# Two output tiles multiplied side by side, k-tile by k-tile, at the start of two projections

**Profile.** How to read it: one execution, slowest core, us unless ns; L and a number is a source line. 1 busy time by engine, 2 the same in 40 slices (tenths; PEclk the granted TensorE clock), 3 DMA queues, 4 the chain that set the end, 5 groups by cost and what they waited for, 6 DMA issues and landing times.

```text
span 760.6 us, 16965 instructions; the slowest of 8 cores (749.6 to 760.6 us)
## 1 busy us (share of the span) xinstructions
PE 715.7 (94%) x5422; PEld 681.1 (90%) x5422; DVE 472.4 (62%) x1000; ACT 400.3 (53%) x874; POOL 360.3 (47%) x355
## 2 busy tenths in 40 slices
PE   3687999999999799999989999999999999999995
PEld 3687999999988789999989889999999979999995
DVE  3578976431458667557854677556877657555555
ACT  4587664443545527655655475655754544344332
POOL 1035356656043344235350464244555659887772
PEclk9789999999999979999999999999999999999998
DMA  8996356655331794744442713433456628787760
GB/s 231 307 277 200 134 170 190 192 195 179 106 111 14 81 168 86 156 76 128 133 136 64 159 58 106 145 80 115 139 190 254 202 107 298 255 277 271 254 225 28
DMA packets 37782, 123.59 MB, mean 162 GB/s; under 512 B 4476, under 2 KB 8752, under 8 KB 37696
## 3 DMA queue, kind: packets, MB, share of 16 engines
q1 hardware_dynamic: 37504, 122.40, 54.5%
q0 software_dynamic: 128, 0.08, 0.0%
q10 hardware_dynamic: 64, 0.03, 0.0%
HBM read 121.94 MB, written 0.56 MB: 161 GB/s over the span
## 4 chain that ended last, share of the span: by engine, by line
PE 73%; DVE 8%; DMA 6%; issue 5%; ACT 5%; POOL 2%; ACTq 0%; DVEq 0%; SPq 0%; POOLq 0%
PE ps L570 19%; PE ps L572 19%; PE ps L571 19%; PE ps L901 5%; DMA w_raw<-in_wts 3%; DMA a_bc<-a_rows 2%; ACT w_hi L964 2%; PE ps L772 1%; PE ps L929 1%; POOL w_lo L1863 1%; PE ps L759 1%; ACT w_raw L971 1%; PE ps L640 1%; PE ps L773 1%; DVE k_t L1469 1%
## 5 line engine op out<-in xcount | busy, mean ns | idle before, releaser
L1863 POOL TENSOR_TENSOR w_lo<-w_raw,w_hi 128x256 fp32r<-128x256 f32 x252 | 230.2, 945 | 272.2 <-ACT w_hi L964 272.2
L570 PE MATMUL ps<-h_hi,w_hi 128*128 128x256 f32 (+2 forms) x640 | 199.7, 312 | 1.7 <-POOL w_lo L1863 1.0
L572 PE MATMUL ps<-h_hi,w_lo 128*128 128x256 f32 (+2 forms) x640 | 195.5, 305 | 0.0
L571 PE MATMUL ps<-h_lo,w_hi 128*128 128x256 f32 (+2 forms) x640 | 195.4, 305 | 0.0
L964 ACT CAST w_hi<-w_raw 128x1024 fp32r<-128x1024 f32 x110 | 114.4, 1047 | 36.0 <-DMA w_raw<-in_wts 26.8
L570 PEld LDWEIGHTS ps<-h_hi,w_hi 128*128 128x128 f32 x640 | 121.7, 190 | 8.3 <-issue 2.7
L572 PEld LDWEIGHTS ps<-h_hi,w_lo 128*128 128x128 f32 x640 | 121.3, 189 | 5.8
L571 PEld LDWEIGHTS ps<-h_lo,w_hi 128*128 128x128 f32 x640 | 121.3, 190 | 5.3
L1288 DVE TENSOR_TENSOR w_lo<-w_raw,w_hi 128x1024 fp32r<-128x1024 f32 x47 | 62.1, 1321 | 36.7 <-ACT w_hi L964 36.2
L971 ACT ACTIVATE w_raw<-w_raw,cs 128x128 f32<-128x128 f32 x256 | 78.3, 393 | 7.7 <-DMA w_raw<-in_wts 7.7
L572 PE MATMUL ps<-w_hi,h_lo 128*128 128x256 f32 x240 | 68.3, 284 | 1.8 <-issue 1.8
(11 more groups left out here) (304 smaller groups left out, 1633.8 us busy)
## 6 DMA issues: line engine op xcount, KB each, us to landing
w_raw<-in_wts SPq DMA_DIRECT2D x183, 512.0 KB, 5.4
f_raw<-in_wts SPq DMA_DIRECT2D x28, 512.0 KB, 6.4
x_in<-in_x SPq DMA_DIRECT2D x4, 512.0 KB, 8.2
x_in<-in_x SPq DMA_DIRECT2D x1, 2048.0 KB, 12.3
m_bc<-m_rows SPq DMA_DIRECT2D x16, 128.0 KB, 8.9
a_bc<-a_rows SPq DMA_DIRECT2D x16, 128.0 KB, 11.7
x_in<-in_ctx SPq DMA_DIRECT2D x1, 1024.0 KB, 8.0
x_win<-in_x SPq DMA_DIRECT2D x1, 1024.0 KB, 7.5
```

The costliest lines, as they stand in the source:

```text
L570: mm(dst, s_hi, m_hi, start=first, stop=False)
L571: mm(dst, s_hi, m_lo, start=False, stop=False)
L572: return mm(dst, s_lo, m_hi, start=False, stop=last)
L1863: ins = gp.tensor_tensor(slots(n)[1][:, part], gates_raw(n)[:, part], slots(n)[0][:, part].bitcast(F32), ALU.subtract)
```

**Starting point.**

| | us |
|---|---|
| median of 3 runs | 760.57 |
| lowest and highest run | 757.02, 779.95 |
| profiled execution: time, span of its slowest core | 762.16, 760.6 |
| TensorE (PE) busy | 715.7 (94%) |
| VectorE (DVE) busy | 472.4 (62%) |
| ScalarE (ACT) busy | 400.3 (53%) |
| GpSimd (POOL) busy | 360.3 (47%) |

**Computes.**

```python
def _mlstm_out(h, p, norm_g, w_out):
    ...
    return (h * jax.nn.sigmoid(p[..., OFF_O:OFF_SB])) @ w_out

def _merge(p, y_m, y_c, w_o):
    gm = jax.nn.sigmoid(p[..., OFF_MG:OFF_MG + D_MODEL])
    gc = jax.nn.sigmoid(p[..., OFF_MG + D_MODEL:IN_COLS])
    return (gm * y_m + gc * y_c) @ w_o

y_x = _merge(px, _mlstm_out(h_lat, px, mnorm_g[l], w_m_out[l]),
             _shortconv_branch(px, sc_conv_w[l], sc_conv_b[l], w_c_out[l]), w_o[l])
x = x + mod_x[:, 2] * y_x
```

**Modification.** A new function runs the first two tiles of a projection together: it waits for the weights and the PSUM banks of both, then for each k-tile waits for the moving operand once and multiplies it into both. The other six tiles go as before. In `wo`, the two transposes of `x_win` that stood ahead of the tiles 0 and 1 both stand ahead of the pair.

```diff
+            def project_two(name, moving, ready):
+
+                for j in range(2):
+                    weights(TILE[name, j])
+                    need(pe, freed[ENTRY[name, j] % RING], ENTRY[name, j] // RING)
+                for k in range(KT):
+                    pe.wait_ge(*ready(k))
+                    for j in range(2):
+                        ins = products(bank(ENTRY[name, j], WIN), (tile(TILE[name, j], k), moving(k)), k == 0, k == KT - 1)
+                        if k == KT - 1:
+                            ins.then_inc(full, 1)
...
-            for j in range(KT):
-                project(("wm", j), pair(br_hi, br_lo, slice(0, WIN)), WIN, each(br_lo_ready) if j == 0 else None)
+            project_two("wm", pair(br_hi, br_lo, slice(0, WIN)), each(br_lo_ready))
+            for j in range(2, KT):
+                project(("wm", j), pair(br_hi, br_lo, slice(0, WIN)), WIN)
...
-                project(("wo", j), pair(mg_hi, mg_lo, slice(0, WIN)), WIN, each(mg_lo_ready) if j == 0 else None)
+                if j == 1:
+                    project_two("wo", pair(mg_hi, mg_lo, slice(0, WIN)), each(mg_lo_ready))
+                elif j > 1:
+                    project(("wo", j), pair(mg_hi, mg_lo, slice(0, WIN)), WIN)
```

**Effect.** New time over old: 1.0084, so slower.

| | before | after |
|---|---|---|
| median, lowest to highest (us) | 761.12, 755.55 to 806.15 (8 runs) | 764.98, 762.46 to 833.72 (8 runs) |
| profiled execution: time, slowest span (us) | 762.16, 760.6 | 764.3, 762.8 |
| PE, DVE, ACT, POOL busy (us) | 715.7, 472.4, 400.3, 360.3 | 714.1, 474.2, 400.1, 359.8 |

The ratio is 1.0084, with a 95% interval of 1.0054 to 1.0113: the change makes the kernel slower by 0.5 to 1.1%. (In some executions, whatever the kernel, the cores of one die show a lower granted clock and take longer, as in the long ones at the top of both ranges; executions and dies without that are compared alone.)

What follows compares the result with a forecast made beforehand. TensorE, 94% busy, was taken as the bound; wm about 2 us late and the wo pair's wait gave +3.5 us in all, with nothing catching up behind. Forecast 764.0 us, range 758.5 to 768.5 us.

Steps and rivals of the forecast that it cites:

- the mechanism: In wm and wo, the pair waits for the second tile's weights and hands its first tile over late, delaying GpSimd's splits: +3.5 us.
- the hand-over of the first `wm` tile: In wm, VectorE gets the first tile only at the pair's end, near 569.0 instead of 566.80: 2.2 us later.
- the GpSimd split of `wm` tile 5: Behind the late first tile, this split moves from 573.00 to about 575.2 and ends at 579.2.
- a wait of 1.7 us for it: In wm, TensorE wants tile 5 at 577.5 and waits 1.7 us for its split weights.
- `wm` ending about 2 us late: At the end of wm, the wait for tile 5's split leaves the projection about 2 us late.
- the waits for `br_lo` (1.3 us) and `mg_lo` (0.74 us): In the first tile of wm and at the start of wo, 1.3 us and 0.74 us of operand waits go.
- The start of `wm`: TensorE waits for the second tile's split, ending at 563.16, and starts near 563.25 instead of 561.60.
- The pair of `wo`: In wo, the pair waits for tile 1's split and ends near 596.5 instead of 593.0: +3.5 us.
- the split of `wo` tile 1: On GpSimd, this split of 584.75 to 588.74 shifts by some 2 us, to end at 590.7.
- the sum of 3.5 us: At the end of the wo pair, the whole forecast delay is 3.5 us, with nothing catching up behind it.

**Why the time rose, and where the forecast was right and wrong.**

**The cause.** Slower was right, and so was the mechanism. TensorE's own work is the same; what sets the pace here is the chain VectorE, ScalarE, GpSimd that splits the coming weights between the steps behind each finished tile. The pair does two harmful things. It can't start before the second tile's weights are split (the pair of `wm` started 11.2 us behind the last product of the memory branch instead of 9.3), and it hands over its first tile only at the end (VectorE took it at 16.8 us instead of 14.5). Each was tested alone in the old order. With the signal of the first tile delayed to the second's and nothing else, the stretch from that last product to the end of `wo` grew from 59.1 to 61.8 us; with only the wait for the second tile's weights it grew to 61.4 us (one core; three others had 62.2 to 63.0 with a fall of the clock); with the whole change it is 62.1 to 62.5 us on cores that keep their clock. With the pair skewed, so that it starts at once and hands over after 11 of 16 steps, it is 59.3 to 60.0 us.

**Steps that held.** The readings are of core 5 of the changed kernel against core 1 of the kernel before, each the slowest. The forecast had the hand-over of the first `wm` tile 2.2 us later (2.3 measured), the GpSimd split of `wm` tile 5 2.2 us later (2.3), a wait of 1.7 us for it (1.72), and `wm` ending about 2 us late (2.2). That the waits for `br_lo` (1.3 us) and `mg_lo` (0.74 us) would go was right too: neither is left. (A wait of 1.73 us that the profile labels `br_lo` was one for weights: their split ended at 562.13, the matmul started at 562.49.)

**The start of `wm`.** The forecast let TensorE start 0.1 us behind the end of the split, it was 0.36 us, and so 1.9 us were lost where 1.65 were forecast. Small.

**The pair of `wo` was mis-sized.** The forecast shifted the split of `wo` tile 1 by 2 us at its old duration, 3.99 us, and let TensorE wait for it, so that the pair would end 3.5 us late. The split started only 1.4 us later, so the steps ahead of it had caught up 0.9 us of their 2.3, and took 3.17 us; TensorE waited 0.93 us and the pair ended 2.4 us late. On cores 3, 4 and 6 of the same execution it took 4.25 us and TensorE waited 2.0 to 2.1 us; core 4, which kept its clock, ended the pair 3.6 us late, near the forecast, but by a shorter shift and a longer split. Which of the two happens is decided by some 10 ns, as the timelines of core 5 and of core 3 show:

```profile
585.15 3.17 POOL L1879 TENSOR_TENSOR w_lo<-w_raw,w_hi 128x256 fp32r<-128x256 f32 x4 [1.87 <-ACT w_hi L980]
...
585.16 1.01 DVE L1734 TENSOR_TENSOR res<-res,h_tok 128x256 f32<-128x256 f32 x1
```

```profile
579.37 0.42 DVE L1734 TENSOR_TENSOR res<-res,h_tok 128x256 f32<-128x256 f32 x1
...
579.38 4.25 POOL L1879 TENSOR_TENSOR w_lo<-w_raw,w_hi 128x256 fp32r<-128x256 f32 x4 [1.88 <-ACT w_hi L980]
```

Where GpSimd starts first, VectorE's sum takes 1.01 us instead of 0.42 and GpSimd's four steps 3.17; where VectorE starts first they take 0.42 and 4.25. It is so on all eight cores: on five GpSimd was 10 to 70 ns ahead, on three VectorE by at most 10 ns. The Trainium skill, SBUF — State Buffer, section "SBUF: two separate sides", states that these two engines share one pair of ports, that an operation with two inputs in SBUF takes it whole, and that whichever starts first keeps it while the other waits. The rows agree.

**A wait left out.** The forecast had nothing behind the `wo` pair; tile 3 of `wo` waited 0.6 to 0.7 us for its GpSimd split on the cores where the pair had waited less. So on these cores the sum of 3.5 us and the some 3.1 us measured agree partly by luck: a term too large stands against one that is missing.

**The clock left out.** The forecast priced a wait at its own length. On 5 of 12 cores in two profiles of the changed kernel the granted clock fell to half, 1.2 GHz, for some 3.4 us close behind a wait of 1.8 to 2.1 us, and about 1.5 us more were lost each time: cores with 64.0 and 65.3 us in one profile, 63.8 to 63.9 in the other. With matmuls that compute nothing of use put into the waits ahead of the pairs, no core's clock fell, and the same cores had 62.4 to 62.6 us; two of the four cores read there had the long split that makes the wait of 2 us, so that the filling itself is tried on two. The Trainium skill, TensorE: Matmul & The Clock Gate, section "What's actually happening", states that a clock gate halves TensorE's clock when the engine has been little busy; the 0.50 in the windows agrees.

**How much of the ratio this explains.** The mean core's stretch grew by 3.7 us between the two profiles (59.2 to 62.9), and the mean of all cores' spans by 3.8 us (755.1 over 15 executions of the kernel before, 758.9 over 7 of the changed one, not taken side by side). The ratio of the slowest cores, 1.0084, would be 6.4 us, its lower end, 1.0054, 4.1 us. It compares 7 executions of the changed kernel (mean 765.0 us) with only 5 of the kernel before (mean 758.6). The later 15 of the kernel before have a mean of 761.5 us, 3.4 us under the changed kernel. So much of the 6.4 us is likely scatter of those five, and the cost nearer to 3 to 4 us; the slowest of eight cores may also more often be one with a fall, and would then grow by more than the mean, but that is argued and not shown.

**What to carry to other kernels.**

Before two tiles are run side by side to hide a wait on their common operand, look at what needs the *first* tile's result and at the time at which the *second* tile's weights are ready: here 2 us of saved waits cost 5 us of new ones. A wait saved on the busiest engine is worth nothing if that engine is then early for the next thing it must wait for; the skewed pair (half of the first tile ahead) won 1.1 us in `wm` and lost 0.97 us waiting for the weights of tile 5. And a wait of about 2 us on TensorE can cost 3.5 us, when the clock falls behind it.

**What the runs showed of the hardware.**

- TensorE's granted clock fell to half for 3.4 us within or close behind waits of 1.8 to 2.7 us, on some cores only (changed kernel 5 of 12 cores, the pair in `wo` alone 5 of 8, where one fall lasted 6.8 us); a fall of 3.4 us cost 1.5 us.
- The same GpSimd split of a weight tile took 3.17 us or 4.25 us, by whether it started some 10 ns ahead of or behind a VectorE addition, which took 1.01 or 0.42 us.
- With only the wait for the second tile's weights added, one core's granted clock was 0.81 for 7.6 us, and its matmuls started 0.133 us apart instead of 0.119.
- A wait labelled `br_lo` or `mg_lo` in the profile was one for weights: 1.73 us ahead of the `wm` pair, with the split's end at 562.13 and the matmul at 562.49; with the pair in `wo` alone 2.58 us ahead of it, with 585.42 and 585.78.
